# The w_mod products of a two-block transformer kernel: from VectorE in the expert stage to TensorE in the mixing stage

**Trace summary.** How to read it: one execution, slowest core, us unless ns; L and a number is a source line. 1 busy time by engine, 2 the same in 40 slices (tenths; PEclk the granted TensorE clock), 3 DMA queues, 4 the chain that set the end, 5 groups by cost and what they waited for, 6 DMA issues and landing times.

```text
span 1930.5 us, 22423 instructions
## 1 busy us (share of the span) xinstructions
PE 1881.2 (97%) x8657; PEld 1520.0 (79%) x8657; DVE 1002.8 (52%) x1305; ACT 723.3 (37%) x879; POOL 86.9 (5%) x55
## 2 busy tenths in 40 slices
PE   6999999999999999999999999999999999999998
PEld 5777778877878888888876888887768778888886
DVE  5444444467985555545666332432134566556455
ACT  5555542352222322322265442343322354344234
POOL 1110010003330000000000000000000000000000
PEclk9999999999999999999999999999999999999999
DMA  4522222326565444544324212213222322333331
GB/s 128 153 66 65 85 67 87 100 66 197 163 190 148 131 131 136 168 138 144 109 66 140 72 44 66 65 43 112 66 88 94 102 66 88 109 87 107 88 93 60
DMA packets 259374, 199.38 MB, mean 103 GB/s; under 512 B 8219, under 2 KB 255191, under 8 KB 258415
## 3 DMA queue, kind: packets, MB, share of 16 engines
q1 hardware_dynamic: 259311, 198.52, 34.1%
HBM read 194.26 MB, written 4.24 MB: 103 GB/s over the span
## 4 chain that ended last, share of the span: by engine, by line
PE 84%; DVE 8%; ACT 4%; issue 2%; DMA 1%; POOL 1%; SPq 0%; ACTq 0%; DVEq 0%; POOLq 0%
PE psum L355 24%; PE psum L357 24%; PE psum L356 24%; DVE wm_sum L1446 3%; ACT w_hi L328 1%; PE psum L2153 1%; DVE pre L434 1%; PE psum L674 1%; PE psum L1049 1%; PE psum L1050 1%; PE psum L1051 1%; PE psum L1763 1%; DVE h_lo L441 1%; PE psum L653 1%; PE psum L1762 1%
## 5 line engine op out<-in xcount | busy, mean ns | idle before, releaser
L355 PE MATMUL psum<-h_hi,w_hi 128*128 128x512 f32 x1672 | 668.4, 400 | 13.1 <-POOL w_lo L332 4.2
L357 PE MATMUL psum<-h_hi,w_lo 128*128 128x512 f32 x1672 | 653.6, 391 | 0.0
L356 PE MATMUL psum<-h_lo,w_hi 128*128 128x512 f32 x1672 | 653.2, 391 | 0.0
L332 DVE TENSOR_TENSOR w_lo<-raw,w_hi 128x2048 fp32r<-128x2048 f32 (+2 forms) x137 | 310.8, 2269 | 297.2 <-ACT w_hi L328 297.1
L355 PEld LDWEIGHTS psum<-h_hi,w_hi 128*128 128x128 f32 x1672 | 315.2, 189 | 95.2 <-issue 20.2
L356 PEld LDWEIGHTS psum<-h_lo,w_hi 128*128 128x128 f32 x1672 | 315.2, 189 | 67.0 <-issue 4.3
L357 PEld LDWEIGHTS psum<-h_hi,w_lo 128*128 128x128 f32 x1672 | 314.8, 188 | 67.0
L328 ACT ACTIVATE w_hi<-raw 128x2048 fp32r<-128x2048 f32 (+2 forms) x148 | 279.3, 1887 | 81.4 <-PE psum L357 73.5
L355 PE MATMUL psum<-d_hi,w_hi 128*128 128x512 f32 x432 | 169.1, 392 | 3.5 <-POOL w_lo L332 3.5
L357 PE MATMUL psum<-d_hi,w_lo 128*128 128x512 f32 x432 | 168.2, 389 | 0.0
L356 PE MATMUL psum<-d_lo,w_hi 128*128 128x512 f32 x432 | 168.1, 389 | 0.0
(11 more groups left out here) (309 smaller groups left out, 1876.8 us busy)
## 6 DMA issues: line engine op xcount, KB each, us to landing
raw<-in_w_up SPq DMA_DIRECT2D x76, 512.0 KB
wm_raw<-in_w_mod SPq DMA_DIRECT2D x24, 1024.0 KB, 5.4
raw<-in_w_down SPq DMA_DIRECT2D x24, 1024.0 KB
raw<-in_w_in SPq DMA_DIRECT2D x18, 1024.0 KB
raw<-in_w_in SPq DMA_DIRECT2D x33, 512.0 KB
raw<-in_w_gate SPq DMA_DIRECT2D x32, 512.0 KB
raw<-in_w_branch_gate SPq DMA_DIRECT2D x8, 1024.0 KB
raw<-in_w_o SPq DMA_DIRECT2D x4, 1024.0 KB
```

Of the source, the lines that this page charges most:

```text
L332: dve.tensor_tensor(w_lo[j][:, 0:tiles, :], raw[j][:, 0:tiles, :], w_hi[j][:, 0:tiles, :].bitcast(F32), ALU.subtract).then_inc(G["lo_ready ...
L355: pe.matmul(to, w_hi[j][:, tile, :], hi_k, start=(k == 0), stop=False)
L356: pe.matmul(to, w_hi[j][:, tile, :], lo_k, start=False, stop=False)
L357: return pe.matmul(to, w_lo[j][:, tile, :], hi_k, start=False, stop=last)
```

**Timings so far.**

| what | before |
|---|---|
| median of 3 runs | 1930.69 us (1929.92 to 1931.05) |
| the profiled execution's own span | 1930.5 us |
| mean granted TensorE clock, share of full speed | 0.994 |
| PE (TensorE matmul) busy | 1881.2 us, 97% |
| VectorE busy | 1002.8 us, 52% |
| `wm_sum` products on VectorE (L1446), 224 of them | 133.9 us busy |
| share of the chain that ended last: PE, VectorE | 84%, 8% |
| `wm_sum` L1446 in that chain | 3% |
| mixing stage, expert stage | about 50 to 300 us, about 420 to 970 us |

**Task.**

```python
silu_c = jax.nn.silu(c)            # one row of 1024
silu_cc = jax.nn.silu(c_ctx)
mod = silu_c @ w_mod[layer] + b_mod[layer]           # 6144 values
sh1, sc1, g1, sh2, sc2, g2 = jnp.split(mod, N_MOD)
mc = jnp.split(silu_cc @ w_mod[layer] + b_mod[layer], N_MOD)   # the first 2048 are used
h = modulate(rms_norm_2(x, norm1_w[layer]), sh1, sc1)
```

**Patch.** The products of both vectors with `w_mod` are made by TensorE in pairs 1 to 3 of the mixing stage, 2048 columns in each. `silu_c` is widened to 32 columns, of which two are filled. For each of 8 rows of tiles, four plain-fp32 matmuls (128 x 32 weights by 512 columns) write to the four quarters of one PSUM bank. Each bank is copied, transposed in four pieces and added to the bias. The bank was that of the transposed attention output, which moves into the second quarter of the bank `Y` within the loop; so `prob_v` waits for the `y_lo` that read it. VectorE's products, TensorE's sums and the loads of `w_mod` leave the expert stage. The broadcast copy of `c` for all heads (`c_all`) becomes one for two heads, loaded for each pair, to make room.

```diff
-        silu_c = sb("silu_c", [P, KC, 2])
+        silu_c = sb("silu_c", [P, KC, 32])
-                c_all = sb("c_all", [P, HEADS, T])
+                c_two = sb("c_two", [P, 2, T])
+                wm_raw = sb("wm_raw", [P, 2, 4 * T])
...
+        def turned_y(m):
+            return (MODS, slice(0, P)) if isinstance(m, int) else (Y, slice(P, 2 * P))
+        def mod_load(sp, m, k):
+            sp.wait_ge(W["wm_free"], 8 * m + k - 7)
+            sp.dma_start(wm_raw[:, k % 2, :], a["w_mod_2"][k * P:(k + 1) * P, bass.ds(4 * T * m - 4 * T, 4 * T)])\
+              .then_inc(W[f"wm_in{k % 2}"], 16)
+        def mod_product(pe, m, k):
+            if k == 0:
+                pe.wait_ge(W["wm_silu"], 3)
+                pe.wait_ge(W["wm_mod"], 3 * m - 2)
+            pe.wait_ge(W[f"wm_in{k % 2}"], 64 * m + 16 * (k // 2) - 48)
+            for i in range(4):
+                done = pe.matmul(psum[32 * i:32 * i + 32, MODS, :], silu_c[:, k, :], wm_raw[:, k % 2, i * T:(i + 1) * T],
+                                 start=(k == 0), stop=(k == KC - 1))
+            done.then_inc(W["wm_free"], 1)
+        def mod_copy(act, m):
+            act.wait_ge(W["wm_free"], 8 * m + 2)
+            act.wait_ge(M["m_qk"], 2 * m + 1)
+            act.activation(mod_row[:, :], psum[:, MODS, :], ACT.Copy).then_inc(W["wm_mod"], 1)
+        def mod_turn(pe, m):
+            pe.wait_ge(W["wm_mod"], 3 * m - 1)
+            for b in range(4):
+                done = pe.transpose(psum[:, MODS, b * P:(b + 1) * P], mod_row[:, b * P:(b + 1) * P], ident)
...
         def prob_v(pe, m, u):
+            if u == 0 or not isinstance(m, int):
+                pe.wait_ge(M["m_y_lo"], 4 * m + u + 1)
...
         def turn_y(pe, m, u):
-            pe.transpose(psum[:, YT, 0:P], y_tok[:, :], ident).then_inc(M["m_y_turned"], 1)
+            bank, cols = turned_y(m)
+            pe.transpose(psum[:, bank, cols], y_tok[:, :], ident).then_inc(M["m_y_turned"], 1)
...
                 def t0():
                     turn_y(pe, p, 0)
+                    mods(0, 1)
                     prob_v(pe, p, 1)
                     turn_prob(pe, p, 2)
                     scores(pe, p, 3)
                 def t1():
                     turn_y(pe, p, 1)
+                    mods(2)
                     prob_v(pe, p, 2)
                     turn_prob(pe, p, 3)
                 def t2():
                     turn_y(pe, p, 2)
+                    mods(3)
                     prob_v(pe, p, 3)
...
                 pe.matmul(psum[:, S1, :], head_blocks, sq[:, 1, :], start=True, stop=True).then_inc(M["m_mean"], 1)
+                mods(2)
...
                 half_slot(pe, j, 1, of_halves, 1)
+                mods(3)
...
                 scores(pe, m, 2)
+                if rest[0] is not nothing:
+                    mod_turn(pe, m)
...
-                    sum_block(q, s - 1)
...
-                    accumulate(dve, block_at(q, s))
```

More of the change, by code:

```diff
@@ L191, in build @@
                 sb = buffers(s)
-                c_all = sb("c_all", [P, HEADS, T])
-                c_row = sb("c_row", [HEADS, T])
+                c_two = sb("c_two", [P, 2, T])
                 c_col = sb("c_col", [P, NT, HEADS])
@@ L200, in build @@
                 prob = sb("prob", [P, 2, T])
+                with ExitStack() as r:
+                    c_row = buffers(r)("c_row", [HEADS, T])
                 prob_t = sb("prob_t", [P, 2, T])
@@ L209, in build @@
                 u_zero = u_pad[:, 0:2]
+                wm_raw = sb("wm_raw", [P, 2, 4 * T])
+                mod_row = q_raw
             with ExitStack() as s:
@@ L229, in build @@
         comb_all = sb("comb_all", [P, PER_GROUP, T])
-        wm_raw = sb("wm_raw", [P, 2, KC, 2 * P])
+        mod_room = sb("mod_room", [P, 2, KC, 2 * P])
         pl = sb("pl", [P, KC, T])
         act_u = sb("act_u", [P, 2, T])
-        wm_sum = sb("wm_sum", [P, 2, 2, 2 * P])
+        sum_room = sb("sum_room", [P, 2, 2, 2 * P])
         rt_row = sb("rt_row", [ROUTE, T])
@@ L534, in start_vector @@
             dve.memset(u_zero, 0.0).then_inc(M["m_y_lo"], 1)
-            dve.memset(ones[:, :], 1.0)
+            dve.memset(ones[:, :], 1.0).then_inc(W["wm_free"], 2)
+            dve.memset(silu_c[:, 0:4, :], 0.0).then_inc(W["wm_mod"], 1)
+            dve.memset(silu_c[:, 4:8, :], 0.0).then_inc(W["wm_silu"], 1)
             for c in range(KC):
@@ L561, in forget_sync, with two_rows @@
             sp.wait_ge(FG["c_all"], 16)
-            sp.dma_start(c_all[:, :, :], scratch_c.rearrange("(o h) t -> o h t", o=1).to_broadcast([P, HEADS, T]))\
-              .then_inc(FG["c_all"], 16)
+            two_rows(sp, 0)
+        def two_rows(sp, m):
+            sp.dma_start(c_two[:, :, :], scratch_c[bass.ds(2 * m, 2), :].rearrange("(o h) t -> o h t", o=1)
+                         .to_broadcast([P, 2, T])).then_inc(FG["c_all"], 16)
         def forget_tensor(pe):
@@ L599, in forget_scalar @@
             act.activation(f_abs, f_abs, ACT.Ln, bias=1.0).then_inc(FG["f_bias"], 1)
+            act.wait_ge(W["wm_silu"], 1)
+            act.wait_ge(S["v_copied"], 1)
+            for v in range(2):
+                act.activation(silu_c[:, :, v:v + 1], vec[:, V_C + 8 * v:V_C + 8 * v + 8]
+                               .rearrange("p (k o) -> p k o", o=1), ACT.Silu).then_inc(W["wm_silu"], 1)
         def forget_vector(dve):
@@ L623, in build, with mod_bias @@
                        "m_y", "m_y_tok", "m_y_turned", "m_y_hi", "m_y_lo", "m_conv")
-        S0, S1, PT0, PT1, Y, YT = 2, 3, 4, 5, 6, 7
+        S0, S1, PT0, PT1, Y, MODS = 2, 3, 4, 5, 6, 7
+        def turned_y(m):
+            return (MODS, slice(0, P)) if isinstance(m, int) else (Y, slice(P, 2 * P))
+        W = semaphores("wm_silu", "wm_in0", "wm_in1", "wm_free", "wm_mod")
+        def mod_load(sp, m, k):
[19 more added lines that the diff above has]
+                done = pe.transpose(psum[:, MODS, b * P:(b + 1) * P], mod_row[:, b * P:(b + 1) * P], ident)
+            done.then_inc(W["wm_mod"], 1)
+        def mod_bias(dve, m):
+            dve.wait_ge(W["wm_mod"], 3 * m)
+            block = psum[:, MODS, :].rearrange("p (b i w) -> p i b w", b=4, i=4)
+            for v in range(2):
+                done = dve.tensor_tensor(mod[:, bass.ds(16 * m - 16, 16), v].rearrange("p (i b) -> p i b", b=4),
+                                         block[:, :, :, v],
+                                         vec[:, bass.ds(V_BMOD + 16 * m - 16, 16)].rearrange("p (i b) -> p i b", b=4),
+                                         ALU.add)
+            done.then_inc(W["wm_mod"], 1)
         def mix_pieces(m, s):
@@ L638, in pair @@
                     load_slot(sp, G_MIX + 4 * m + s, (G_MIX + s) % 2, mix_pieces(m, s))
-                    if isinstance(m, int) and s == 2:
-                        forget_sync(sp)
+                    if s == 2:
+                        if isinstance(m, int):
+                            forget_sync(sp)
+                        else:
+                            sp.wait_ge(M["m_bias"], 8 * m)
+                            two_rows(sp, m)
+                    if not isinstance(m, int):
+                        mod_load(sp, m, 2 * s)
+                        mod_load(sp, m, 2 * s + 1)
             pair(0)
@@ L680, in turn_y @@
             pe.wait_ge(M["m_y_lo"], 4 * m + u + 1)
-            pe.transpose(psum[:, YT, 0:P], y_tok[:, :], ident).then_inc(M["m_y_turned"], 1)
+            if isinstance(m, int):
+                pe.wait_ge(W["wm_mod"], 10)
+            bank, cols = turned_y(m)
+            pe.transpose(psum[:, bank, cols], y_tok[:, :], ident).then_inc(M["m_y_turned"], 1)
         def mix_tensor(pe):
@@ L686, in after, with mods @@
             def after(p):
+                def mods(*quads):
+                    if not isinstance(p, int):
+                        for k in quads:
+                            mod_product(pe, p + 1, k)
                 def t0():
                     turn_y(pe, p, 0)
+                    mods(0, 1)
                     prob_v(pe, p, 1)
@@ L708, in pair, with mods @@
                 g, j = G_MIX + 4 * m, G_MIX % 2
+                def mods(s):
+                    if rest[0] is not nothing:
+                        mod_product(pe, m, 2 * s)
+                        mod_product(pe, m, 2 * s + 1)
                 rest[0]()
@@ L784, in y_hi @@
                 act.wait_ge(M["m_y_turned"], 4 * m + u + 1)
-                act.activation(d_hi[:, bass.ds(m, 1), u * P:(u + 1) * P], psum[:, YT:YT + 1, 0:P], ACT.Copy)\
+                bank, cols = turned_y(m)
+                act.activation(d_hi[:, bass.ds(m, 1), u * P:(u + 1) * P], psum[:, bank:bank + 1, cols], ACT.Copy)\
                    .then_inc(M["m_y_hi"], 1)
@@ L858, in pair @@
                 split_hi(act, g + 4, j)
+                if rest[0] is not nothing:
+                    mod_copy(act, m)
                 act.wait_ge(M["m_yc"], m + 1)
@@ L903, in y_lo @@
                 block = d_hi[:, bass.ds(m, 1), u * P:(u + 1) * P].bitcast(F32)
```

(24 more changed lines are left out.)

**Estimate beforehand.** TensorE was taken to bound both stages: 1930.7 - 21 (expert stage's return) + 49 (three mixing pairs) + 3 (lowered clock) = 1962 us, range 1944 to 1990, with slower at 0.89.

**After the run.** New time over old: 1.0244, so slower.

The changed kernel took 1977.49 us (median; 1975.66 to 1978.30), against 1930.54 us before (here the median of four executions): a ratio of 1.0244, 95% interval 1.0230 to 1.0259, or 47 us more. The profiled execution spans 1975.6 us, 45.1 us more than the one of before.

The account below looks back on a forecast made before the run.

Parts of the forecast that it names:

- The expert stage returns about 21 us: Expert stage: TensorE back at its undisturbed tile rate; first group's 100 us becomes 84.5, later 400 us save 5.5; 16 to 27.
- Four products on quarters of the array take about 1.1 us: Mixing stage: one group of four plain-fp32 products on array quarters takes about 1.1 us; 8 groups in each of three pairs.
- the halves: Mixing stage, kernel before: two heads' plain-fp32 score products of 512 columns on array halves hold the PE for 1.06 us.
- quarters in turn: Mixing stage: four products one after another take 3.4 us; groups fill the waits, but the kernel takes about 2000 us.
- `prob_v` is held until `y_lo` in steps 0 and 2 for about 5 us each: Mixing stage: step 2 holds TensorE 4.8 us, one group filling 1.1; step 0 some 5 us, filled by two groups.
- a pair loses 16.4 us: Mixing stage: about 5 + 1.3 + 5 for the steps, 4.4 for four other groups, 0.7 for transposition; 49 us for three.
- The idle stretches lower the clock for a while: Mixing stage: TensorE's idle stretches may lower its clock for a while, costing some 3 us in all.
- waits that vanish: Strongest opposing case: `y_lo` comes early enough, 24 groups cost 20 us, expert stage returns 27, giving 1925 us; faster 0.07.

**Why the forecast of a slower kernel held, and what its sum missed.**

The main cause of the loss is that the turned attention output moved into the PSUM bank that `prob_v` (the product of the attention's probabilities with the values) writes, so that TensorE waits there for `y_lo`, VectorE's last read of the turned output. The change cost 47 us; with the turned output of two steps in other banks, and nothing else undone but the order of two operations, the kernel took 1941.7 us in place of 1977.5, and with the waits alone added to the kernel before it took 1984.7 us in place of 1930.3.

Point by point:

- *The expert stage returns about 21 us.* Mis-sized, though inside its stated bounds of 16 to 27: the kernel before without the products took 25.0 us less. The forecast took tile counts of two windows of 100 us and multiplied them out, to 15.5 us for the first expert group and 5.5 us for the later ones. Without the products the first group's worth of tiles took 17.6 us less and the rest of the stage 8.1 us less. Of this return the changed kernel's expert stage shows only 20.6 us, since its own down projections became slower; that this is near 21 is an accident.
- *Four products on quarters of the array take about 1.1 us, if they run side by side as the halves seem to.* Right: 0.93 us, as long as one plain-fp32 matmul on the whole array (0.95 us). The alternative, quarters in turn for some 2000 us, is out.
- *`prob_v` is held until `y_lo` in steps 0 and 2 for about 5 us each, and the products only fill part of it; a pair loses 16.4 us.* Right. The starts of `prob_v` follow `y_lo` by 0.1 us, the idle time is 7.4 us a pair, and products with their transposition add 8.1 us: 15.5 us, or 46.6 us for three pairs. With the waits and no products in the pair, the idle time was 5.1 us in step 0 and 5.0 us in step 2.
- *The idle stretches lower the clock for a while, some 3 us in all.* This step failed in size. The three pairs are 59.2 us longer; less 46.6 us this leaves 12.6 us, while their granted clock is 0.93 to 0.96 in place of 1.00. By another way, the other banks gave back 35.8 us, of which 22.3 us were idle time, and 13.5 us are left. After each long wait matmuls ran at half rate for some microseconds (granted clock 0.50). The forecast saw the danger, had no row to size it by, and priced it at a quarter.
- *Not in the sum at all: the place of the operands.* The forecast put it at nothing without a reason. The wider `silu_c` moved the tensors behind it by 960 bytes, and matmuls reading those ran 233 ns apart in place of 227. An empty gap of that size cost the kernel before 10.1 us.

The sum with measured terms: -25.0 (return) + 46.6 (waits, products, transposition) + 12.6 (clock) + 10.1 (place) = 44.3 us, against 47 in the medians and 45.1 in the profiled executions; the last 1 to 3 us are not assigned. The forecast of 1962 us missed by 15.5 us, nearly all of it the clock and the place; the return, being larger than forecast, hid some of that. The direction came from one reading: in the kernel before, `y_lo` ended some 5 us after the turned y was ready, because weight splits stand ahead of it on ScalarE (1.90 us) and VectorE (2.29 us).

With the turned output of two steps in other banks and the operands back at their old places the time was 1929.2 us, the same as before (ratio 0.9988 to 1.0007); this is close to the 1925 us that the forecast gave for waits that vanish. So moving the products off VectorE is worth nothing here even when well placed: 144 us of VectorE work gave 25 us, and TensorE, which bounds both stages, pays about as much.

**What to carry to other kernels.**

Before two tiles share a PSUM bank, look up when the reader of the first really ends: a tile whose reader stands behind long operations in its engine's queue holds the bank for the whole queue, here 5 us for a copy of 0.27 us and a subtraction of 0.28 us, and TensorE pays again in clock after the wait. Another bank that was idle in that step cost nothing and gave back 35.8 us. The Trainium skill (PSUM — Partial Sum Buffer, section PSUM bank collisions raise a hardware error) asks for guards by bank and quadrant, not by address, which is why another column of the same bank is no way out; no run here left the wait out within one bank. And when a buffer early in the memory map grows, compare the spacing of the matmuls on the operands behind it: a stage that the change doesn't touch can slow down.

**What the runs showed of the hardware that was not expected.**

- The place of the moving operand in memory sets the rate of f32r matmuls of 128 x 512 at full clock: 227 ns or 233 ns from start to start (0.68 or 0.70 us for a tile of three) after a shift of 960 bytes per partition, on five families of tensors at once. Which property of the address decides, or whether it is the distance from the weights, which did not move, is open; only this one shift and its undoing were run.
- Four plain-fp32 matmuls of 128 x 32 weights by 512 columns, on the four quarters, hold the array for 0.93 us together where two groups follow each other. A group by itself between whole-array matmuls held it 0.99 us, so changing between quarters and the whole array cost some 0.1 us there (an estimate: twice 0.99 less 1.86).
- Waits of 3 to 4 us twice in 76 to 78 us lowered the mean granted clock of a pair to 0.93 to 0.96, and of 5 us twice, with one of 1.2 us between, to 0.87 to 0.91; at the lower level (granted clock 0.50) the scores held the array for 2.01 us in place of 1.06.
